# Two joined transformer blocks: raw tokens are turned in the first block, norms go into the turning product in the second, and the experts' gather reads residual tokens

### What is the reference?

```python
def hybrid_layer(x, ...):                       # twice
    h = rms_norm(x, g_mix_norm); proj = h @ w_in
    # split: mLSTM q,k,v,o and gates; moba q,k,v; latent q and kv
    hm = rms_norm(mlstm_chunkwise(...), g_mlstm_out) * sigmoid(m_o)
    ha = rms_norm(moba_attention(...), g_moba_out)
    hl = rms_norm(causal_block_attention(...), g_mla_out)
    x = x + concatenate([hm, ha, hl]) @ w_out
    h2 = rms_norm(x, g_mlp_norm)
    return x + square(relu(h2 @ w_up)) @ w_down

def second_block(x, c, ...):
    cond = silu(c)
    for i in range(2):
        sh1, sc1, g1, sh2, sc2, g2 = split(cond @ ada_w[i] + ada_b[i], 6)
        h = modulate(rmsnorm(x, norm_g[i, 0]), sh1, sc1)     # h * (1 + sc) + sh
        y = conv_mixers(h, ...) if i == 0 else attn_mixers(h, ...)
        x = x + g1 * y
        h = modulate(rmsnorm(x, norm_g[i, 1]), sh2, sc2)
        x = x + g2 * hier_moe(h, ...)   # 32 experts, 2 per token, 512 hidden features
    return rmsnorm(x, final_norm_g)
```

### Which lines change?

In the first block the residual tokens are transposed as they are, in halves, and the gain is put on in the drain (by ScalarE and VectorE in turn); the token's reciprocal root is put on later, in the drains of the products, by a broadcast row for the products whose tokens lie along the free side, and squared in the last residual sum of the MLP. The mLSTM's products for all four heads are done at once, between the projections of the other mixers, and the product with `w_out` starts before the last mixer is ready. The conditioning sums are transposed in 32 x 32 blocks and reduced by VectorE, so that one product of 192 columns a layer is left. The layer loop is unrolled, and the second layer's small loads come earlier. In the second block the residual tokens are multiplied with a diagonal of the reciprocal roots, which turns and scales them in one product. The experts' gather multiplies residual tokens with a matrix that holds the reciprocal root, four experts at a time, so that it comes out turned; two pairs of experts form one step. The final gain is loaded ahead, and the output leaves in two halves.

```diff
+            def raw_transposes(use):
+                for t in range(TT):
...
+                    for c in range(DT):
+                        last = pe.transpose(B(4 + c // 2)[:, (c % 2) * S + t * P:(c % 2) * S + t * P + P], xres[:, t, c * P:c * P + P], ident[:, :])
...
-            def ada_sum(l, c):
-                pe.wait_ge(s["ada_acc"], 24 * l + 2 * c + 4)
-                pe.wait_ge(s["ada_drained"], 12 * l + c + 2)
-                pe.matmul(B(6), ones[:, :], ada_acc[:, c % 2, :], start=True, stop=True).then_inc(s["ada_filled"], 1)
+            def ada_sum(l):
+                pe.wait_ge(s["ada_red"], l + 1)
+                pe.matmul(B(6)[:, 0:192], same32[:, :], ada_red.rearrange("p c b -> p (c b)"), start=True, stop=True).then_inc(s["ada_filled"], 1)
...
-            def norm2(prefix, nth):
-                pe.wait_ge(s2["xn_ready"], 2 * nth + 2)
-                transposes2([prefix + str(i) for i in range(4)], lambda c, t: xn[:, t, c * P:c * P + P])
+            def norm2(nth, experts=False):
+                for t in range(TT):
+                    pe.wait_ge(s2["xd_ready"], 2 * nth + t + 1)
+                    for c in range(DT):
+                        x = xres[:, t, c:c + DT * (P - 1) + 1:DT] if experts else xres[:, t, c * P:c * P + P]
+                        last = pe.matmul(B(4 + c // 2)[:, (c % 2) * S + t * P:(c % 2) * S + t * P + P], x, dg2[:, t, :], start=True, stop=True)
...
-                        for hf, b in ((0, X), (1, T)):
-                            for t in range(TT):
-                                last = pe.matmul(b, pick[:, t, :], xn[:, t, 512 * hf:512 * hf + 512], start=(t == 0), stop=(t == TT - 1))
...
-                            for d in range(4):
-                                last = pe.transpose(b[:, d * P:d * P + P], xg[:, (4 * hf + d) * P:(4 * hf + d) * P + P], ident[:, :])
+                def gather(r, banks):
+                    for d in range(4 * r, 4 * r + 4):
+                        b = banks[d % 4 // 2]
+                        for t in range(TT):
+                            last = pe.matmul(b[:, (d % 2) * S:(d % 2) * S + S], xres[:, t, d:d + DT * (P - 1) + 1:DT], pick[:, t, :],
+                                             start=(t == 0), stop=(t == TT - 1))
+                    last.then_inc(m["gathered"], 1)
...
+                def quad(it, more):
+                    pa_, pb_ = 2 * it, 2 * it + 1
+                    hidden(it, 0)
+                    pe.wait_ge(m["pickg_ready"], it + 1)
+                    gates_turned(it, 0)
+                    hidden_turned(pa_)
+                    down(pa_, 0)
+                    down(pa_, 1)
+                    hidden(it, 1)
+                    pe.wait_ge(m["pg_drained"], pa_ + 2)
+                    scatter(0)
+                    hidden_turned(pb_)
+                    scatter(1).then_inc(m["scattered"], 1)
+                    gates_turned(it, 1)
+                    down(pb_, 0)
+                    if more:
...
+                        gather(0, (X, T))
+                    down(pb_, 1)
+                    if more:
...
+                        gather(1, (X, T))
...
-            def norm_x(l, name, nth):
-                full_squares(l, name)
-                r = rs(l, name)
-                for t in range(TT):
-                    dve.tensor_scalar(xn[:, t, :], xres[:, t, :], r[:, t:t + 1], None, ALU.mult).then_inc(s["xn_ready"], 1)
...
+                    dve.scalar_tensor_tensor(xres[:, t, :], bank[:, 2 * t:2 * t + 2, :].rearrange("p b n -> p (b n)"), rr[:, t:t + 1], xres[:, t, :],
+                                             ALU.mult, ALU.add).then_inc(s["x_half" if t == 0 else "x_done"], 1)
...
+            def diagonal(t, r):
+                dve.tensor_scalar(dg2[:, t, :], ident[:, :], r, None, ALU.mult).then_inc(s2["xd_ready"], 1)
```

More of the change, by code:

```diff
@@ L406, in _ @@
                         sp.dma_start(wgate[:, :, 32 * g:32 * g + 4], w_in[l, :, :, C_IF + 4 * g:C_IF + 4 * g + 4]).then_inc(s["layer_small_in"], 16)
+            layer_small(0)
+            for l in range(L1):
                 loads = [(wide(U_QK, 512), w_in[l, :, :, 0:512])]
@@ L489, in moe_stream @@
                 return n
[L491 to L496, removed]
             sp.wait_ge(s2["job_filled"], JOB2["ab9"] + 1)
@@ L589, in power @@
                 pool.tensor_tensor(rstd[:, i, 0:cols], stat[:, i, 0:cols], mhalf[:, 0:cols], ALU.pow).then_inc(s["rstd_ready"], 1)
-            with pool.Fori(0, L1) as l:
+            for l in range(L1):
                 own.start(base + l * CHAIN)
@@ L756, in _ @@
                         filled(natural(l, nm + str(t), t, wide(u, n), n))
-                pe.wait_ge(s["aqk_ready"], l + 1)
-                transposes(l, ["aT0", "aT1"], lambda c, t: qkv[:, t, c * P:c * P + P], 4)
-                pe.wait_ge(s["lora_ready"], l + 1)
-                transposes(l, ["cT0", "cT1", "cT2"], lambda c, t: qkv[:, t, CQ + c * P:CQ + c * P + P], 5)
-                pe.wait_ge(s["job_drained"], NJ * l + JOB["aT1"] + 1)
-                scores(None, moba_q, moba_k, CAUSAL)
+                pe.wait_ge(s["rows_ready"], l + 1)
+                for h in range(HM):
+                    last = pe.matmul(B(6 + h // 2)[:, (h % 2) * S:(h % 2) * S + S], pickh[:, h, :], rows[4], start=True, stop=True)
+                last.then_inc(s["m_bc"], 1)
+                unit(l, U_R2)
+                filled(natural(l, "r20", 0, wide(U_R2, 416), 416))
                 pe.wait_ge(s["rows_exp"], l + 1)
@@ L771, in _ @@
                 filled(last)
+                pe.wait_ge(s["aqk_ready"], l + 1)
+                transposes(l, ["aT0", "aT1"], lambda c, t: qkv[:, t, c * P:c * P + P], 4)
+                filled(natural(l, "r21", 1, wide(U_R2, 416), 416))
+                pe.wait_ge(s["job_drained"], NJ * l + JOB["aT1"] + 1)
+                pe.wait_ge(s["m_arg"], l + 1)
+                scores(None, moba_q, moba_k, CAUSAL)
                 unit(l, U_V)
@@ new lines, in _ @@
+                for h in range(HM):
+                    q = qkT[64 * (h % 2):64 * (h % 2) + 64, h // 2, :]
+                    k = qkT[64 * (h % 2):64 * (h % 2) + 64, 2 + h // 2, :]
+                    pe.matmul(B(4 + h)[:, 0:S], k[:, 0:P], q, start=True, stop=True)
+                    last = pe.matmul(B(4 + h)[:, S:3 * P], k[:, P:S], q[:, P:S], start=True, stop=True)
+                last.then_inc(s["m_s"], 1)
+                unit(l, U_O)
+                filled(natural(l, "o0", 0, wide(U_O, 512), 512))
@@ new lines, in _ @@
+                pe.wait_ge(s["m_p"], l + 1)
+                for h in range(HM):
+                    pm, b = mls[:, h, :], B(4 + h)
+                    pe.matmul(b[:, 0:129], pm[:, 0:P], vext[:, 0, h, :], start=True, stop=True)
+                    pe.matmul(b[:, 129:258], pm[:, P:S], vext[:, 0, h, :], start=True, stop=False)
+                    last = pe.matmul(b[:, 129:258], pm[:, S:3 * P], vext[:, 1, h, :], start=False, stop=True)
+                last.then_inc(s["m_num"], 1)
+                filled(natural(l, "o1", 1, wide(U_O, 512), 512))
@@ L812, in _, with out_product @@
-                pe.wait_ge(s["m_h"], 4 * l + 4)
+                pe.wait_ge(s["m_h"], l + 1)
                 pe.wait_ge(s["job_drained"], NJ * l + JOB["lT3"] + 1)
                 scores(None, mla_q, mla_k, CAUSAL)
+                pe.wait_ge(s["heads_ready"], l + 1)
+                transposes(l, ["mix0", "mix1", "mix2"], lambda c, t: xn[:, t, c * P:c * P + P], 6)
+                pe.wait_ge(s["job_drained"], NJ * l + JOB["mix2"] + 1)
+                def out_product(u, t, hf, k0, k1):
+                    w = wide(U_OUT + u, 1024, 4)
+                    for k in range(k0, k1):
+                        last = pe.matmul(B(2 * t + hf), mT[:, 4 * u + k, t * P:t * P + P], w[:, k, 512 * hf:512 * hf + 512],
+                                         start=(u == 0 and k == 0), stop=(u == 1 and k == 3), skip_group_check=True)
+                    return last
@@ L831, in _ @@
                 for t in range(TT):
[L832 to L834 removed]
+                    for hf in range(2):
+                        last = out_product(1, t, hf, 2, 4)
+                    last.then_inc(s["out_half"], 1)
+                raw_transposes(2 * l + 1)
                 for i, (kind, u) in enumerate(MLP_ORDER):
@@ new lines, in hidden @@
+                def hidden(it, j):
+                    pr = 2 * it + j
+                    x = xeT[:, :, P * j:P * j + P]
+                    pe.wait_ge(m["y_drained"], 2 * pr + 2)
+                    for b, c, name in ((G, 0, "g_filled"), (U, 1, "u_filled")):
+                        pe.wait_ge(landedM[c], 16 * pr + 16)
+                        pe.wait_ge(landedM[c + 3], 16 * pr + 16)
+                        for k in range(DT):
+                            if c == 0 and j == 0 and k in (0, 4):
+                                pe.wait_ge(m["xt_drained"], 2 * it + 1 + k // 4)
+                            last = product(b, x, (wslot[c], wslot[c + 3]), k, DT, 0)
```

(164 more changed lines are left out.)

879 lines of the change are left out of this document (438 added, 441 removed).

### What does the profiler show before the change?

One profiled execution on the slowest core, in us unless ns is written; L12 is line 12 of the kernel. 1 busy time (PEld: TensorE's weight loads), 2 busy tenths in 40 slices (PEclk: granted clock), 3 DMA queues, 4 the chain that ended last, 5 costly groups with the idle time before them and its releaser, 6 DMA issues.

```text
span 2389.0 us, 23408 instructions
## 1 busy us (share of the span) xinstructions
PE 2130.4 (89%) x8158; PEld 1165.2 (49%) x8158; DVE 972.0 (41%) x2089; ACT 375.3 (16%) x809; POOL 86.2 (4%) x168
## 2 busy tenths in 40 slices
PE   6878999789789998859999999979986999999996
PEld 4555666446466667633333333347664433333332
DVE  3253552134254406847677666733142211111112
ACT  2320001113110001011111111111231111111111
POOL 1111110010011000000000000000000000000000
PEclk9969999899799999979999999998968999999999
DMA  6314885232178742416999999953312599999994
GB/s 230 131 62 170 313 290 181 100 124 106 36 269 307 253 166 106 174 41 282 398 395 404 408 398 396 398 208 106 141 71 73 215 408 397 397 397 397 396 398 183
DMA packets 109511, 592.65 MB, mean 248 GB/s; under 512 B 16647, under 2 KB 21254, under 8 KB 84870
## 3 DMA queue, kind: packets, MB, share of 16 engines
q1 hardware_dynamic: 96390, 541.48, 57.0%
q0 software_dynamic: 13056, 50.33, 6.0%
HBM read 590.74 MB, written 1.05 MB: 248 GB/s over the span
## 4 chain that ended last, share of the span: by engine, by line
PE 69%; issue 22%; DVE 6%; POOL 2%; ACT 1%; DVEq 0%; POOLq 0%; ACTq 0%
PE bank L971 28%; PE bank L698 8%; PE bank L711 7%; PE bank L874 6%; PE bank L961 5%; PE bank L984 5%; PE bank L895 3%; PE bank L1059 1%; PE bank L992 1%; POOL rstd L589 1%; PE bank L1092 1%; PE bank L1007 1%; DVE work L1987 1%; DVE work L1985 1%; PE bank L719 1%
## 5 line engine op out<-in xcount | busy, mean ns | idle before, releaser
L971 PE MATMUL bank<-ring,work 128*64 128x512 f32 x3072 | 673.3, 594 | 32.3 <-DVE work L1987 25.1
L971 PEld LDWEIGHTS bank<-ring,work 128*64 128x64 f32 x3072 | 243.8, 137 | 438.0 <-issue 406.9
L1970 DVE SCALAR_TENSOR_TENSOR work<-work 128x512 f32<-128x512 f32 x384 | 257.3, 745 | 5.7 <-DVE work L1967 5.7
L698 PE MATMUL bank<-hT,ring 128*128 128x256 f32 x1024 | 223.8, 379 | 2.0 <-ACT hT L1142 2.0
L711 PE MATMUL bank<-ring,work 128*128 128x512 f32 x512 | 222.0, 592 | 0.0
L698 PEld LDWEIGHTS bank<-hT,ring 128*128 128x128 f32 x1024 | 194.4, 190 | 35.1 <-issue 9.5
L711 PEld LDWEIGHTS bank<-ring,work 128*128 128x128 f32 x512 | 97.3, 190 | 121.6 <-issue 121.5
L1672 DVE SCALAR_TENSOR_TENSOR work<-ring,cond,work 128x512 f32<-128x512 f32 x168 | 126.3, 752 | 29.6 <-DMA ring<-in_ada_w 23.9
L874 PE MATMUL bank<-hT,ring 128*128 128x256 f32 x608 | 133.9, 383 | 1.5 <-ACT hT L1255 1.5
L656 PE MATMUL bank<-ring,hT 128*128 128x512 f32 (+1 forms) x320 | 133.7, 578 | 0.0
L961 PE MATMUL bank<-work 128*128 128x512 f32 x272 | 127.8, 593 | 1.6 <-ACT work L1322 1.6
(11 more groups left out here) (353 smaller groups left out, 1861.6 us busy)
## 6 DMA issues: line engine op xcount, KB each, us to landing
ring<-in_moe_w_gate SPq DMA_DIRECT2D x64, 2048.0 KB, 8.2
ring<-in_moe_w_up SPq DMA_DIRECT2D x64, 2048.0 KB, 11.7
ring<-in_moe_w_down SPq DMA_DIRECT2D x64, 2048.0 KB, 12.7
ring<-in_ada_w POOLq DMA_DIRECT2D x48, 1024.0 KB, 5.9
ring<-in_w_up SPq DMA_DIRECT2D x16, 2048.0 KB, 8.8
ring<-in_w_down SPq DMA_DIRECT2D x16, 2048.0 KB, 7.8
ring<-in_w_in SPq DMA_DIRECT2D x10, 2048.0 KB, 8.3
ring<-in_cd_w_in SPq DMA_DIRECT2D x6, 2048.0 KB, 7.9
```

The costliest lines, as they stand in the source:

```text
L698: last = pe.matmul(B(4 + b)[:, (c % 2) * S:(c % 2) * S + S], w[:, k, c * P:c * P + P], hT[:, k, :], start=(k == 0), stop=(k == DT - 1))
L971: last = pe.matmul(b[h, :], x[:, k, h], w[e][:, k, c0:c0 + 512], start=(k == 0), stop=(k == kk - 1))
L1970: mo.do(dve.scalar_tensor_tensor(fl(bias[:, h]), mask_b, rbt[:, bass.ds(12 * bk + h, 1)], fl(bias[:, h]), ALU.mult, ALU.add))
```

### What were the times without the change?

| what | before |
|---|---|
| median of the timed runs | 2393.95 us |
| profiled execution: its own time / its span | 2390.58 us / 2389.0 us |
| TensorE busy | 2130.4 us (89%) |
| VectorE / ScalarE busy | 972.0 us / 375.3 us |
| moved by DMA | 592.65 MB, mean 248 GB/s |
| stretch 120 to 180 us (first layer's mixers): TensorE busy, granted clock, DMA share | 46.84 us, 0.69, 0.16 |
| stretch 300 to 360 us (first layer's wide products): the same | 60.00 us, 1.00, 0.82 |
| stretch 1020 to 1080 us (into the first expert loop): the same | 37.61 us, 0.76, 0.12 |

### What happened to the run time?

Change in run time: -7.4%.

The kernel after takes 2217.31 us (median of 4 runs, 2214.19 to 2221.4) against 2394.38 us before (median of 4): 177 us less, ratio 0.926, 95% interval 0.9242 to 0.9277.

What follows compares the result with a forecast made beforehand. It took TensorE and DMA transfers as close limits in the expert loops, elsewhere TensorE or its waits on VectorE. Terms 40 + 20 + 28 + 18 + 8 + 30 + 15 = 159 us gave 2235 us, range 2175 to 2300.

Steps and rivals of the forecast that it cites:

- The conditioning sums: First block's wide products, where TensorE never idles: the long sums, 24.5 us, come off nearly whole, 20 us.
- The first block's norms: First block's waits for normalised tokens, 37.9 us, shrink to a residual add and a drain: 28 us.
- The first block's mixers: Linear-attention part moves beside other products and second-layer loads come early: 30 us, added VectorE work mostly off the path.
- the clock: Fewer stalls keep TensorE's granted clock up where it stood at 0.69 in one stretch: 15 us, an estimate.
- the second layer's small loads: In the first block's mixers, these loads come early, as part of that term's 30 us.
- The expert loops: Both loops, about 970 us: TensorE would give back about 53 us, transfers at 0.96 allow some 4%; 40 us counted.
- the two waits inside a pair of experts: Expert loops: scatters and gathers laid beside about half of these waits, 25.1 + 15.7 us.
- The second block's norms: Waits of 39.4 us keep statistics and diagonal on the path; halves overlap, turning products cost more than transposes: 18 us.
- The end: The final norm, its late gain load and the output in two halves: 8 us.

### Why the prediction held, and which steps of it missed

The forecast was 2235 us with a range of 2175 to 2300 us, and the time is 2217.31 us. The main cause is the first block's TensorE: in its mixers and norms it stood idle for 80.2 us before and 19.5 us after, and its busy time there fell from 336.4 to 303.6 us for nearly the same products. That is 93.5 us of the 174.6 us between the two profiled executions. Put back singly into the kernel after, the norms ahead of the turning cost 30.6 us, the linear attention's products put back behind the turning of the latent queries and keys 20.6 us, the output product started only behind the last mixer 23.4 us; put back together they cost 81.9 us, with 71.0 us of idle time in the same stretches, and 77.2 of the 93.5 us returned. So it is the waits that made the difference. What took them off is the norms' row factor, put on behind the products, and the order of the work. The other 16 us of the 93.5 us were not put back by a run.

Why busy time fell as well can be read from the same products at two clocks. TensorE's groups of the two attentions' scores, values and turned probabilities, in the kernel before (busy us, mean ns | idle before):

```profile
L667 PE MATMUL bank<-work 64*128 64x128 f32 (+3 forms) x64 | 16.7, 434 | 2.8 <-DVE xn L1635 2.8
...
L684 PE MATMUL bank<-work 128*128 128x64 f32 x96 | 16.3, 348 | 1.4 <-ACT work L1162 1.4
...
L675 PE MATMUL bank<-ident,work 128*128 128x128 f32 x48 | 9.4, 354 | 4.5 <-ACT work L1154 4.5
```

and in the kernel after:

```profile
L677 PE MATMUL bank<-work 64*128 64x128 f32 (+3 forms) x64 | 11.5, 331 | 2.1 <-ACT work L1255 2.1
...
L694 PE MATMUL bank<-work 128*128 128x64 f32 x96 | 11.1, 273 | 0.0
...
L685 PE MATMUL bank<-ident,work 128*128 128x128 f32 x48 | 5.9, 272 | 0.0
```

The counts are equal and the busy time goes from 42.4 to 28.5 us. Between its two levels, 1.2 and 2.4 GHz, the granted clock averaged 0.88 and 0.87 in the two layers' mixers before, and 0.98 and 1.00 after; it fell where TensorE had stood idle. The Trainium skill, "TensorE: Matmul & The Clock Gate", section "HAM oscillation — how this bites in real kernels", says of a kernel with short bursts of products that the waits between them throttle the engine to half its clock, and advises to restructure so that it stays warm. The trace agrees: 0.66 in the 15.2 us around the norm ahead of the wide products, 1.00 in the 4.0 us left of it.

Point by point:

- The conditioning sums, forecast as 20 us because the wide products never idle: the two stretches are 19.4 us shorter, with no idle time before or after. Right in size and in reason.
- The first block's norms, forecast as 28 us: 39.0 us, and 1.1 us at the start. Under-sized. The forecast took the named wait (37.9 us) less a rest of some 10 us. TensorE's idle time fell from 39.9 to 6.2 us, which is 33.7 us. The forecast also left out that the transposes behind the wait ran at the low clock, 3.7 us in place of 2.0 us each time, 5.3 us in all. Of the idle time, 5.6 us lie between the layers and were no part of the norm: at the turn of the layer loop VectorE stood idle between the residual sum and the squares, and nothing in the profile released it. With the loop unrolled and the norm put back it did not. That the unrolling did this is read from the two traces and not tried by a run. Here is the squares' line in the kernel before, and then in the run with the norms put back:

```profile
459.22 2.29 DVE L1409 TENSOR_TENSOR xn<-xres 128x2048 f32<-128x2048 f32 x1 [5.71 <-issue]
```

```profile
419.02 2.29 DVE L1601 TENSOR_TENSOR xn<-xres 128x2048 f32<-128x2048 f32 x1 [0.15 <-DVE xres L2002]
```

- The first block's mixers, 30 us and 15 us for the clock: 54.5 us. Right mechanism, too small by 10 us. One reason in it missed: the second layer's small loads were said to help by coming early, but TensorE's one wait on such loads, 9.5 us, is that of the first layer at the start of the kernel, and it is still 8.6 us.
- The expert loops, 40 us: 38.1 us, but by another way than forecast, so that it is luck how close the two lie. The step that failed is that TensorE would give back 53 us and the transfers would stop it at 40 us. By the two traces, TensorE gave back 38 us by itself, 23.2 us of busy and 14.9 us of idle time. The 33.2 us of turned rows went away, and the gather became 15.3 us slower (133.5 against 118.2 us). Of the 40.8 us of the two waits inside a pair of experts 7.6 us came back where 20 us were forecast, and 7.3 us of short waits ahead of the hidden products went too. A term that the forecast lacked is a scatter: the kernel before does one ahead of the first pair's hidden products, when there is nothing to scatter yet, and without it the scatters went from 127.8 to 119.6 us, 16 records fewer in the two loops. By the starts of the hidden products, a step of two pairs went from 63.1 to 61.3 us, 14.6 us over the eight steps of a loop, and the first and last steps gave another 5.3 us in the first loop and 3.6 us in the second. The transfers did not stop it. With the gather's weights read from neighbouring features the second loop went on from 491.0 to 483.4 us, at a DMA share of 0.99.
- The second block's norms, 18 us: 13.6 us. Three of the four are shorter, by 6.5, 5.6 and 6.2 us; the one ahead of the attention mixers is 4.7 us longer. In the two ahead of the experts, 1.9 and 2.4 us of this are only moved: the sum for a gate row now stands behind the router's product, ahead of the wait for the routing.
- The end, 8 us: 4.1 us. And 4.8 us net, mostly from the routing of tokens to experts, were not in the forecast. All terms together gave 174.6 us where 159 us were forecast.

The longer norm can be read from TensorE's timeline. Before (start us, us, engine, line, ... [idle before <- releaser]):

```profile
1595.57 3.55 PE L861 MATMUL bank<-ident,xn 128*128 128x128 f32 x16 [10.03 <-DVE xn L1738]
1598.96 1.95 PE L883 MATMUL bank<-work,ones 128*128 128x128 f32 x16
```

and after:

```profile
1444.20 6.21 PE L935 MATMUL bank<-dg,xres 128*128 128x128 f32 x32 [7.22 <-DVE dg L1763]
1453.33 3.75 PE L960 MATMUL bank<-work,ones 128*128 128x128 f32 x16 [2.92 <-DVE work L2001]
```

The product with the diagonal is 32 records where the transposes were 16, and 6.21 us where they took 3.55 us. VectorE now drains half of it, so the diagonal for the gate row comes late; TensorE waits 2.92 us for it and then does the gate row at a granted clock of 0.50, in 3.75 us where it took 1.95 us. What the shorter wait for the tokens gave (7.22 against 10.03 us) is more than spent. This was read from the two traces, not tried by a run.

### What carries over to other kernels?

A wait of TensorE can cost more than its length, as the products behind it can run slower; here 60.7 us less idle time came with 32.7 us less busy time. So look at the granted clock and the mean duration of equal records behind each wait. Work that is ready can be laid into such a wait by order alone, and a row factor of a norm can be put on behind the product. Where two limits lie close together, check by a run which of them binds: a DMA share of 0.96 was not the transfers' last word, as it went on to 0.99 when TensorE got faster.

### What did the runs show of the hardware that was not expected?

Reading every eighth float32 feature as weights, a step of 32 bytes, makes a weight load take 335 ns where neighbouring features take 190 ns; over the 256 records of one expert loop's gathers that is 7.6 us of the loop's time. The Trainium skill, "SBUF — State Buffer", section "Door 1: The DMA port swizzle (why `[64,N]` ≈ `[32,N]`)", says that successive accesses in one 16-byte line run at full bandwidth and that each step to a new line pays; the trace agrees for a step of 32 bytes. The transfers followed TensorE: within one run the loop with the slow loads moved 412 GB/s in a 60 us stretch and the loop with the fast ones 416 GB/s, where 398 GB/s had been measured before the change. That slots came free sooner is the reading of it.
